# Recurrent heads of a hybrid decoder step: level products ahead of the variance, value pages moved forward

### Which function is being tuned?

```python
# gated recurrence, chunks of 64 positions; b is the running sum of the log gates of a chunk
o_inter = einsum('bhcd,bhde->bhce', qc * exp(b), S)
dec = exp(where(mask, b[t] - b[s], -inf))
att = einsum('bhtd,bhsd,bhtsd->bhts', qc, kc, dec)
o = o_inter + einsum('bhts,bhse->bhte', att, vc)
S = exp(b_last) * S + einsum('bhsd,bhse->bhde', kc * exp(b_last - b), vc)
# head norm and gate
oa = o * rsqrt(mean(o * o) + EPS) * gn * sigmoid(ga)
# a sample's attention: 16 pages of 128 cached positions; the 3 best blocks of 2 pages count
p = softmax(concat([s_sel, s_own]))
ob = einsum('bthk,bthkd->bthd', p_sel, v_sel) + p_own * v_new
```

### What was edited?

Three things are changed, all in `hgrn_head`.

1. On VectorE, piece 3 of the next head's gates (the step `qe`) is called ahead of the wait for the column sum and of the variance, and no longer behind it. So `qe` no longer tells TensorE that `var` is done.
2. On TensorE, the level products of head h, which overwrite bank `mix0`, therefore also wait for the variance of head h - 1.
3. On TensorE, the 16 value pages stand elsewhere: pages 2 to 7 ahead of U (0 to 7 in head 0), 8 to 10 ahead of the outputs, 11 and 12 ahead of `so`, 13 to 15 ahead of the column sum. Before, these were 2 to 5 (0 to 5), 6 to 9, 10 and 11, and 12 to 15.

```diff
--- before.py
+++ after.py
@@ -612,6 +612,8 @@
                 tr(m[5][0:8, 0:P], ka[par][:, SEQ:TOK], ident[:, :])
                 tr(m[5][0:8, P:2 * P], ze[:, Z_IA + h, SEQ:TOK], ident[:, :]).then_inc(HP.sem, HP.one("t8"))
                 pe.wait_ge(GV.sem, GV.before(h + 1))
+                if h:
+                    pe.wait_ge(HV.sem, HV.at("var", h - 1))
                 for c, banks in enumerate(((0, 1), (3, 4))):
                     for l in range(LEVELS + 1):
                         s = slice(c * P, (c + 1) * P)
@@ -620,7 +622,7 @@
                                  stop=(l in (3, LEVELS)), skip_group_check=True)
                     ins.then_inc(HP.sem, HP.one(f"lev{c}"))
                 attention_scores(h)
-                value_pages(h, 2 if h else 0, 6)
+                value_pages(h, 2 if h else 0, 8)
                 pe.wait_ge(HA.sem, HA.at("k_rows", h))
                 pe.wait_ge(HV.sem, HV.at("att1", h))
                 for c in range(NCH):
@@ -634,7 +636,7 @@
                     mm(m[1 + k][:, :], kv8[:, 0:P], vm8[:, 4 * k:4 * k + 4, :], start=True, stop=True)\
                         .then_inc(HP.sem, HP.one(f"kv_{w}"))
                 attention_values(h)
-                value_pages(h, 6, 10)
+                value_pages(h, 8, 11)
                 pe.wait_ge(HV.sem, HV.at("s4", h))
                 for c in range(2):
                     mm(m[5][:, c * P:(c + 1) * P], hv[:, c, :], Aatt[:, c, :], start=(c == 0), stop=False, skip_group_check=True)
@@ -642,7 +644,7 @@
                     ins = mm(m[5][:, c * CHUNK:(c + 1) * CHUNK], Sst[:, c - 1, :], qdec[:, c * CHUNK:(c + 1) * CHUNK],
                              start=False, stop=(c == NCH - 1), skip_group_check=True)
                 ins.then_inc(HP.sem, HP.one("o"))
-                value_pages(h, 10, 12)
+                value_pages(h, 11, 13)
                 pe.wait_ge(HV.sem, HV.at(f"sn{DEC - 1}", h))
                 for b in range(DEC):
                     ins = mm(m[3][0:8, 0:P], qm[:, b, :], S0[:, b, :], start=(b == 0), stop=(b == DEC - 1))
@@ -653,7 +655,7 @@
                 attention_weights(h)
                 pe.wait_ge(HA.sem, HA.at("so8", h))
                 mm(m[4][:, 0:8], so8[:, :], ident[0:8, 0:8], start=True, stop=True).then_inc(HP.sem, HP.one("so_turned"))
-                value_pages(h, 12, 16)
+                value_pages(h, 13, 16)
                 pe.wait_ge(HA.sem, HA.at("square", h))
                 mm(m[0][:, 0:TOK], ones[:, :], t1[:, :], start=True, stop=True).then_inc(HP.sem, HP.one("ssum"))
                 attention_out(h)
@@ -1454,13 +1456,12 @@
                 attention_scale(h)
                 if more:
                     hgrn_gates(h + 1, 2)
+                    hgrn_gates(h + 1, 3)
                 else:
                     sample_shares()
 
                 dve.wait_ge(HP.sem, HP.at("ssum", h))
                 v.tensor_scalar(hvar[:, :], m[0][:, 0:TOK], 1.0 / P, EPS, ALU.mult, ALU.add).then_inc(HV.sem, HV.one("var"))
-                if more:
-                    hgrn_gates(h + 1, 3)
                 dve.wait_ge(HA.sem, HA.at("rough", h))
                 refine(t1[:, :], hvar[:, :], t2[:, :], root_a[:, :], HV, ("n1", "n2", "rstd"), h)
                 dve.wait_ge(HV.sem, HV.at("rstd", h))
```

### What did one profiled run look like?

The page is one execution under the profiler, slowest core; times in us unless marked ns, Lnnn a source line. Parts: engine busy times, 40 slices in busy tenths (PEclk is TensorE's granted clock), DMA queues, the critical chain, the costliest instruction groups (busy, mean ns, idle before and its releaser), DMA issues.

```text
span 2973.7 us, 68329 instructions
## 1 busy us (share of the span) xinstructions
PE 2811.6 (95%) x22433; PEld 2647.1 (89%) x22433; DVE 2042.8 (69%) x5743; ACT 1488.0 (50%) x2942; POOL 145.2 (5%) x278
## 2 busy tenths in 40 slices
PE   7999987889999999999999999998899999999997
PEld 6789874448999999999999888887899999999997
DVE  4799997775676776576566656665567777657656
ACT  4445623334577554454454445454567655445444
POOL 0122122220000000000000000000000000000000
PEclk9999988888999999999999999998999999999999
DMA  5699988886555555555565656565455555555554
GB/s 207 233 337 363 350 291 315 322 343 213 173 183 184 183 178 183 178 182 189 167 189 188 226 191 220 191 208 191 146 170 176 185 182 178 183 183 181 185 169 135
DMA packets 181632, 628.09 MB, mean 211 GB/s; under 512 B 19568, under 2 KB 40448, under 8 KB 177136
## 3 DMA queue, kind: packets, MB, share of 16 engines
q1 hardware_dynamic: 135056, 449.74, 45.0%
q0 software_dynamic: 37952, 138.98, 12.7%
q10 hardware_dynamic: 8480, 37.59, 3.5%
HBM read 597.50 MB, written 28.73 MB: 211 GB/s over the span
## 4 chain that ended last, share of the span: by engine, by line
PE 76%; DVE 15%; DMA 3%; issue 3%; ACT 2%; ACTq 0%; DVEq 0%; POOLq 0%; SPq 0%; POOL 0%
PE stream L508 23%; PE stream L509 23%; PE stream L510 22%; DVE kring L1347 5%; DVE wlo L1221 3%; DMA kring<-in_cache_k 2%; PE stream L584 1%; PE mix L634 1%; PE mix L735 1%; DMA vring<-in_cache_v 1%; PE mix L742 1%; PE mix L702 0%; DVE QE L1411 0%; DMA raw<-in_w_even_in 0%; DVE r L1550 0%
## 5 line engine op out<-in xcount | busy, mean ns | idle before, releaser
L872 ACT ACTIVATE whi<-raw 128x512 fp32r<-128x512 f32 (+1 forms) x1640 | 983.1, 619 | 891.4 <-PE stream L510 794.9
L1221 DVE TENSOR_TENSOR wlo<-raw,whi 128x512 fp32r<-128x512 f32 (+1 forms) x1640 | 1061.6, 678 | 513.5 <-ACT whi L872 497.4
L508 PE MATMUL stream<-hB_hi,whi 128*128 128x264 f32 x2816 | 800.2, 284 | 2.5 <-DVE ab L1288 2.5
L509 PE MATMUL stream<-hB_lo,whi 128*128 128x264 f32 x2816 | 798.5, 284 | 0.0
L510 PE MATMUL stream<-hB_hi,wlo 128*128 128x264 f32 x2816 | 798.0, 283 | 0.0
L508 PE MATMUL stream<-hA_hi,whi 128*128 128x264 f32 x2464 | 718.5, 292 | 50.6 <-DVE wlo L1221 25.8
L509 PE MATMUL stream<-hA_lo,whi 128*128 128x264 f32 x2464 | 704.4, 286 | 0.0
L510 PE MATMUL stream<-hA_hi,wlo 128*128 128x264 f32 x2464 | 703.9, 286 | 0.0
L508 PEld LDWEIGHTS stream<-hA_hi,whi 128*128 128x128 f32 x2464 | 470.5, 191 | 78.4 <-issue 34.6
L508 PEld LDWEIGHTS stream<-hB_hi,whi 128*128 128x128 f32 x2816 | 531.0, 189 | 3.0 <-DVE wlo L1221 2.9
L509 PEld LDWEIGHTS stream<-hB_lo,whi 128*128 128x128 f32 x2816 | 531.4, 189 | 0.1
(11 more groups left out here) (309 smaller groups left out, 2710.1 us busy)
## 6 DMA issues: line engine op xcount, KB each, us to landing
raw<-in_w_f_in SPq DMA_DIRECT2D x352, 512.0 KB, 3.3
kring<-in_cache_k POOLq DMA_DIRECT2D x128, 512.0 KB, 6.3
raw<-in_w_f_o SPq DMA_DIRECT2D x128, 512.0 KB, 3.2
raw<-in_w_odd_in SPq DMA_DIRECT2D x128, 512.0 KB, 3.9
raw<-in_w_even_in SPq DMA_DIRECT2D x112, 512.0 KB, 6.4
vring<-in_cache_v POOLq DMA_DIRECT2D x92, 512.0 KB, 6.5
raw<-in_w_f_o SPq DMA_DIRECT2D x64, 384.0 KB, 3.5
v_spare<-in_cache_v POOLq DMA_DIRECT2D x36, 512.0 KB, 6.4
```

The costliest lines, as they stand in the source:

```text
L508: mm(bank, hi, p.src[0][:, kt, :], start=first, stop=False)
L509: mm(bank, hi, p.src[1][:, kt, :], start=False, stop=False)
L872: A(whi[:, 4 * j + k, 0:n], raw[:, 4 * j + k, 0:n], ACT.Copy).then_inc(hi_done, 1)
L1221: v.tensor_tensor(wlo[:, 4 * j + k, 0:n], raw[:, 4 * j + k, 0:n], whi[:, 4 * j + k, 0:n].bitcast(F32), ALU.subtract).then_inc(lo_done, 1)
```

### How fast was the old version?

| | |
|---|---|
| median of 3 runs | 2980.44 us (2974.52 to 2989.17) |
| time of the profiled execution | 2975.31 us |
| its span | 2973.7 us |
| TensorE busy | 2811.6 us, 95% |
| VectorE busy | 2042.8 us, 69% |
| ScalarE busy | 1488.0 us, 50% |
| mean granted clock of TensorE | 0.971 |
| seven heads, 476.5 to 679.3 us | 202.8 us; TensorE busy 170.05, VectorE 143.87, ScalarE 64.08 us |

### Did it help?

Change in run time: +0.43%.

The changed kernel takes 2988.12 us (median of 20 runs, 2983.47 to 2992.55), the kernel before 2974.73 us in the same 20 rounds (2970.1 to 2989.17): a ratio of 1.0043, interval 1.0036 to 1.0051. It is 13.4 us slower. The three runs of the kernel before that the prediction started from had a median of 2980.44 us, 5.7 us above that of all its runs.

What follows compares the result with a forecast made beforehand. Each head was bound by a VectorE/ScalarE relay, VectorE, then TensorE at half clock after a gap. Seven successions -1.1 us, head 0 +1.0, last head -0.5: -0.6 us, some -1 with page 15; 2979.5 us, range 2966 to 2991.

Steps and rivals of the forecast that it cites:

- one page fewer on the path from U to T gives 0.78 us a head: TensorE, state products (U) to ScalarE's copy of `so` (T): three value pages for four save 0.78 us at 1.2 GHz.
- I therefore leave the clock as it is: TensorE behind its gap ahead of the state products: clock stays at half rate in each head, as before the change.
- Rival 4: TensorE's half-rate spells last through the output products in every head: +8 us, 2988 us; chance 0.11.
- The relay: VectorE and ScalarE, copy of `so` (T) to `qdec`: QE delays the variance, `qdec` at T+10.29 for T+9.67, +0.62 us a head.
- The gap: TensorE's wait for VectorE ahead of the state products: 3.6 us, where one head before showed 3.39 us.
- Head 0: First recurrent head: state products now stand behind page 7, 3 to 4 us later; net +1.0 us, bounds 0 and +2.5.
- The last head: Last recurrent head, without QE: column sum 0.48 us earlier, counted as -0.5 us.
- The DMA hole: DMA engines, 0.10 busy from 556.1 to 559.5 us with all page slots full: closes, as slots come free earlier.
- Rival 1: TensorE keeps its full clock behind a short gap: -3.1 us a head, -25 us in eight, 2955 us; chance 0.07.
- Rival 2: VectorE's swap of QE and variance is free; page savings remain: some -7 us, 2973 us; chance 0.13.
- Rival 3: Page 7 comes late ahead of the state products in every head: 2 us each, +16 us, 2995 us; chance 0.07.
- My own sign of being wrong: Recurrent heads whose mean differs by more than 1 us from 28.97 us would make the forecast wrong.

### Why was the prediction wrong?

**The step that failed** is the term "one page fewer on the path from U to T gives 0.78 us a head", and with it "I therefore leave the clock as it is". It measured +1.12 us a head, 13.50 us for 12.38 us, and 7 x 1.9 us = 13.3 us lie between the two, of the 14.5 us between the forecast's sum (-0.6 us) and the pieces measured (+13.9 us); head 0 is the other 1.2 us. I had priced a page at the rate in force and held the spell for given, the same before and after. The page itself saved 0.54 us a head and not 0.78 us. The spell isn't given: its length in the kernel before is 3.41, 6.83 or 10.24 us from head to head, by where the clock's changes fall against U, and low time costs half its length (6.83 us more of it made U to T 14.9 us for 11.6 us in one and the same kernel). Between U and T it grew by 3.32 us a head; the order on VectorE alone accounts for 1.21 us of that, order and pages together for the rest. Rival 4 named this mechanism. I gave it 0.11, for "as in the head of 30.1 us" was one head of seven to me, though three of the eight spells of the kernel before were 10.24 us long already. That its time, 2988 us, is the measured 2988.12 us is luck: it was counted from a median 5.7 us above that of the twenty runs, and as a change it was +7.6 us, for +13.4 us measured.

**The relay** was right in every number (+0.62 us a head, T+10.30 us), and so was what I said of the level products: t8 holds them back to T+6.8 us behind v_saved, after the variance. What I hadn't seen is that 0.62 us changes the step of the heads. The order alone gave +8.6 us, twice the relay.

**The gap** was forecast at 3.6 us. Right ahead of U it is 3.08 us in the mean (2.10 to 3.72 us), but in three heads a wait of 0.63 to 1.33 us for page 7 stands just before it; with these TensorE is idle for 3.54 us a head, for 3.49 us before. The idle time is the same, and the spells are longer. So the gap's length alone doesn't tell what it costs. The Trainium skill ("TensorE: Matmul & The Clock Gate", section "HAM oscillation — how this bites in real kernels") says that pauses let the clock fall; the trace agrees: each head has its fall at this gap, from 1.27 us before U to 0.39 us behind it, and the products put into the gap removed the fall in six of seven heads.

**Head 0**: forecast +1.0 us within 0 and +2.5 us, measured +2.2 us against before and +2.8 us by experiment. Page 7 came at 468.1 and not at 467.0 to 467.6 us. **The last head**: right. **The DMA hole** was expected to go, and it became shallower: the DMA engines are 0.20 busy from 534.8 to 538.2 us and 0.31 from 565.2 to 568.6 us, for the 0.10 before. The wait for page 15 is gone in all seven heads, as forecast. **Rival 1** didn't come by itself, but its price was right: 12.38 - 0.78 - 3.1 = 8.5 us for U to T, and 8.41 us was measured with the clock up. **Rival 2** fell with the relay. **Rival 3**: page 7 was waited for in three of the seven heads, inside the gap and at no cost; it cost time only once the heads were short.

The range, 2966 to 2991 us, holds 2988.12 us, and the change of 0.43% lies within the 0.5% that I had called same; but 20 runs told it from nothing, and it was slower where I had forecast 1 us faster. My own sign of being wrong did come: the mean head is 30.71 us, 1.7 us from 28.97 us.

### What carries over to other kernels?

Where TensorE has a gap in every turn of a loop and its clock falls there, price an edit not at the rate in force but by what it does to the length of the low spell: list the granted clock's falls and rises of every turn first, with their place against the gap. If all turns have the distance of those falls, or the times of one kernel come in two groups, small gains and losses on the path may not add up, as 0.67 us a head did not here, and the first thing to try is to fill the gap with work, useful or not, and to look for the next limit then. An order that moves a long operation ahead of a short one that heads a relay costs the long one's time less what hid behind it (here 0.62 us a head), however early the operation's own reader could start.
